# Splitting the weights three pieces ahead from the twelfth piece on

**Trace summary.** One profiled execution on the slowest core, in us unless ns is written; L12 is line 12 of the kernel. 1 busy time (PEld: TensorE's weight loads), 2 busy tenths in 40 slices (PEclk: granted clock), 3 DMA queues, 4 the chain that ended last, 5 costly groups with the idle time before them and its releaser, 6 DMA issues.

```text
span 2549.4 us, 30085 instructions
## 1 busy us (share of the span) xinstructions
PE 2517.9 (99%) x11400; PEld 2073.1 (81%) x11400; DVE 1855.2 (73%) x2335; ACT 1259.0 (49%) x1731; POOL 3.9 (0%) x11
## 2 busy tenths in 40 slices
PE   7999999999999999999999999999999999999998
PEld 6788888888878888888888788888888888888886
DVE  8999999999877677557765667665666674456665
ACT  4445777764554444444444545554554444444443
POOL 0000000000000000000000000000000000000000
PEclk9999999999999999999999999999999999999999
DMA  9998566888946656665655554445455555555553
GB/s 383 353 344 330 215 232 216 288 299 322 359 180 228 220 211 237 245 232 205 225 208 201 183 200 174 157 182 198 181 183 197 198 200 198 197 196 189 193 198 116
DMA packets 80787, 578.23 MB, mean 227 GB/s; under 512 B 9166, under 2 KB 9462, under 8 KB 10881
## 3 DMA queue, kind: packets, MB, share of 16 engines
q1 hardware_dynamic: 79056, 567.25, 61.3%
q10 hardware_dynamic: 1074, 6.37, 0.7%
q0 software_dynamic: 512, 2.69, 0.3%
HBM read 574.15 MB, written 3.70 MB: 227 GB/s over the span
## 4 chain that ended last, share of the span: by engine, by line
PE 95%; DVE 2%; DMA 2%; ACT 1%; issue 1%; SPq 0%; DVEq 0%; ACTq 0%
PE bank L768 92%; DMA raw<-in_w_in 1%; PE bank L707 1%; DMA aside<-in_w_in 1%; DVE wlo L1659 0%; PE bank L921 0%; PE bank L969 0%; ACT whi L1092 0%; PE bank L1012 0%; PE bank L883 0%; DVE X L1652 0%; PE bank L904 0%; PE bank L1032 0%; PE bank L733 0%; PE bank L830 0%
## 5 line engine op out<-in xcount | busy, mean ns | idle before, releaser
L1659 DVE TENSOR_TENSOR wlo<-raw,whi 128x1024 fp32r<-128x1024 f32 x878 | 1063.9, 1224 | 558.3 <-ACT whi L1092 555.7
L1092 ACT ACTIVATE whi<-raw 128x1024 fp32r<-128x1024 f32 x878 | 918.8, 1059 | 910.9 <-PE bank L768 756.2
L768 PE MATMUL bank<-whi,HTh 128*128 128x512 f32 x2560 | 698.5, 394 | 11.1 <-ACT HTh L1092 4.6
L768 PE MATMUL bank<-wlo,HTh 128*128 128x512 f32 x2560 | 687.0, 390 | 0.0
L768 PE MATMUL bank<-whi,HTl 128*128 128x512 f32 x2560 | 687.0, 390 | 0.0
L768 PEld LDWEIGHTS bank<-whi,HTh 128*128 128x128 f32 x2560 | 474.1, 188 | 112.9 <-issue 9.4
L768 PEld LDWEIGHTS bank<-wlo,HTh 128*128 128x128 f32 x2560 | 481.4, 188 | 101.1
L768 PEld LDWEIGHTS bank<-whi,HTl 128*128 128x128 f32 x2560 | 480.9, 188 | 101.4
L1669 DVE CUSTOM_DVE_ANT_0 raw<-raw,GT,VECS 128x2048 f32<-128x2048 f32 x95 | 223.1, 2350 | 2.4 <-DMA raw<-in_w_ada 1.9
L768 PE MATMUL bank<-whi,ACTl 128*128 128x512 f32 x704 | 188.8, 389 | 0.0
L768 PE MATMUL bank<-whi,ACTh 128*128 128x512 f32 x704 | 188.8, 389 | 0.0
(11 more groups left out here) (243 smaller groups left out, 1187.0 us busy)
## 6 DMA issues: line engine op xcount, KB each, us to landing
raw<-in_w_in SPq DMA_DIRECT2D x126, 1024.0 KB, 5.0
raw<-in_w_ada SPq DMA_DIRECT2D x95, 1024.0 KB, 6.3
raw<-in_w_gate SPq DMA_DIRECT2D x88, 1024.0 KB, 4.8
raw<-in_w_up SPq DMA_DIRECT2D x88, 1024.0 KB, 4.8
raw<-in_w_down SPq DMA_DIRECT2D x88, 1024.0 KB, 4.8
raw<-in_w_o SPq DMA_DIRECT2D x16, 1024.0 KB, 6.9
raw<-in_w_out SPq DMA_DIRECT2D x16, 1024.0 KB, 4.8
raw<-in_w_attn_out SPq DMA_DIRECT2D x8, 1024.0 KB, 5.4
```

Source lines behind the costliest of these rows:

```text
L768: i = e.matmul(bank[2 * ch.st + t][:, :], (xl if ps == 1 else xh)[:, k, tk(t)], (lo if ps == 2 else hi)[:, j * 512:j * 512 + 512], start=c ...
L1092: return e.activation(dst, src, ACT.Copy, scale=scale)
L1659: e.tensor_tensor(lo, src, r32(hi), S_).then_inc(lo_done, 1)
```

**Timings so far.**

- median of 3 runs: 2550.99 us (2550.92 to 2551.52)
- profiled execution, its own time: 2551.26 us
- its span in the trace: 2549.4 us
- TensorE busy: 2517.9 us (99%)
- VectorE busy: 1855.2 us (73%)
- ScalarE busy: 1259.0 us (49%)
- moved by DMA: 578.23 MB, mean 227 GB/s
- mean granted TensorE clock: 0.997

**Reference program.**

```python
mod = c_act @ w_ada[l] + b_ada[l]
sh1, sc1, gt1, sh2, sc2, gt2 = jnp.split(mod[:, None, :], 6, axis=-1)
h = rms_norm(x, g_pre_mix[l]) * (1.0 + sc1) + sh1
proj = h @ w_in[l]
u_glu, q, k, v, qi, ki, wi, gates = jnp.split(proj, [OFF_1, ..., OFF_7], axis=-1)
...
```

**Patch.** The lead of the split and of the low part is two pieces up to slot 11; slot 12 takes pieces 14 and 15, and from slot 13 on each slot takes piece s + 3. Before, the slot with two pieces was 80. The place within a slot still changes at 80.

```diff
     WIDE = M["kiwi"]
+    LEAD = 12
...
     def ahead(s):
-        return [p for p in (s + AHEAD, s + AHEAD + 1) if p < NP and (p == s + AHEAD and s <= WIDE or p > s + AHEAD and s >= WIDE)]
+        return [p for p in (s + AHEAD, s + AHEAD + 1) if p < NP and (p == s + AHEAD and s <= LEAD or p > s + AHEAD and s >= LEAD)]
```

**Predicted.** The prediction took TensorE to bound the kernel between the thirteenth piece and the indexer's keys. Its terms, 1.4 + 0.5 - 0.5, gave about 1.4 us more: 2552.4 us, range 2550.0 to 2556.5.

**After the run.** Change in run time: +0.19%.

The change made the kernel a little slower: 2555.43 us (median of 21 runs, 2552.48 to 2559.69) against 2550.87 us (21 runs, 2548.27 to 2553.15). The ratio is 1.0019 with a 95% interval of [1.0014, 1.0025], so some 4.6 us. It lies within 0.2% by the medians and inside the predicted range, but 3 us above the likeliest case.

A forecast was written before the change was run, and what follows sets the result against it.

The forecast's parts named there:

- a longer lead has almost nothing to win: Between the thirteenth piece and the indexer's keys TensorE is busy 69.97 of 70 us; faster by over 0.2% had chance 0.03.
- copies and sums which free banks for TensorE move behind work on later weights: Each split copy and low part moves one slot forward, ahead of evictions TensorE needs sooner; for even pieces binding them to later transfers.
- The term of 1.4 us for VectorE's sum near 188 us: VectorE's sum would stand behind weights arriving at 186.64 us and end at 189.5, 1.4 us late, about once.
- The term of 0.5 us for ScalarE's copy: ScalarE's copy at 206.30 us would come one split, 1.0 us, later; some 0.5 us reaches the transposes behind it.
- The gain of 0.5 us at most: Buffers released sooner would win 0.5 us at most, since the DMA engines are near full.
- The rival with a clear loss: DMA no faster than its use makes evictions wait 0.7 us in some ten row groups: 2558 us; slower by over 0.2%: 0.09.

**Why the prediction was right in kind and too small in size.**

The measured outcome is a loss of some 4.6 us (2555.43 against 2550.87 us, ratio 1.0019 with an interval of 1.0014 to 1.0025). Its main cause: in slots 60 to 79 (a slot is the turn of one piece of weights) ScalarE's and VectorE's small jobs, on which TensorE's transposes wait, are placed behind the first piece of a unit of weights that has not landed yet. A unit is one transfer of 1 MB and holds two pieces; each piece needs a split copy by ScalarE, and then a subtraction by VectorE that gives its low part. With the lead of three in these slots alone the kernel lost 3.4 us; its trace loses 4.1 us there, 1.5 of them by a fall of TensorE's clock behind the wait. With the lead everywhere but the `w_ada` transfers cut to a quarter, the kernel took 2549.52 us, no more than the old order with the same cut (2550.07 us), though VectorE was about as full as before (38.10 to 39.96 us of each 40 from 100 to 220 us). So it is the landing, not the engines' load alone, that the new order runs into.

- **That a longer lead has almost nothing to win** was right. TensorE had been busy for 69.97 of 70 us from 180 to 250 us, and no variant with full transfers came out faster than the kernel before.
- **That copies and sums which free banks for TensorE move behind work on later weights, and so behind a transfer,** was right, and is the mechanism of the loss.
- **The term of 1.4 us for VectorE's sum near 188 us** came out near its size, and in part by luck. It assumed one long delay, with the sum behind a unit that lands at 186.64 us. In the trace after, that unit had landed at 183.53 us, and three small delays of some 0.3 us each came instead, at 176, 182 and 187 us, where VectorE's sum ended 0.15 us before TensorE took the bank. Only before the first of them had VectorE waited, 0.59 us, for new weights; the other two sums stood behind a reduction and a low part. From 78 to 207 us the traced loss is 0.8 us in the full change, and 1.65 and 1.8 us in two more traces with the same order there. With the lead in slots 12 to 59 alone the kernel's median was 2.0 us above, with an interval that also holds zero. With only ScalarE three ahead its trace lost nothing up to 207 us, which puts this part down to VectorE's order.
- **The term of 0.5 us for ScalarE's copy is the step that failed.** The prediction took the copy of 206.30 us, which the first transposes read, to come one split copy later, 1.0 us. That copy came at 205.06 us, and the transposes behind it, at 206.60 in place of 207.13 us, waited for nothing. It lies in an even slot, 62, where the piece three ahead is the second of a unit that has landed. What cost the time is the next small copy, which the prediction left out. In the odd slot 63 the piece three ahead is the first of the next unit. There ScalarE waited 4.77 us for the transfer, its copy for the transposes started at 211.86 in place of 208.20 us, and TensorE waited 2.52 us. A second wait of 1.04 us came at 237 us in the same way, behind a split copy that had waited 3.93 us for its transfer. The traced loss between slots 63 and 77 was 3.8 us and not 0.5.
- **The gain of 0.5 us at most** can't be told from scatter. The trace of the change is 1.29 us ahead at 78 us, but the kernel that changes nothing up to slot 60 is 0.97 us ahead at the same place, and a third, which has the full change up to there, is 0.29 us behind. The early landing at 183.53 us proves no gain either: in the trace that changes nothing up to slot 60 the same unit landed at 184.43 us.
- **The rival with a clear loss, 2558 us by some ten further waits of 0.7 us for evictions,** did not come. With ScalarE alone three ahead the kernel did take 2557.92 us, but by waits from 205 us on and a fall of the clock, and not by a wait that comes back in each block of columns.

Letting ScalarE do its small copies ahead of the split copies in slots 61 to 79 took the wait of 2.52 us away and still gave 2555.19 us: TensorE then waited for VectorE's sum (0.73 us) and product (1.22 us), and the sum stood behind the low part of the unit just landed. Behind 207 us this trace lost 2.15 us in place of 3.8, which the median does not show. So undoing one engine's order was not enough here; undoing both was not tried. What stays open is how the loss divides to better than 1 or 2 us: traced parts and medians differ by up to 1.7 us, and only one execution of each kernel has a trace.

**What to carry to other kernels.**

Where an engine takes its jobs in program order, raising the lead of a prefetch by one can move the small jobs of a slot behind one more landing. Look at the slots of each parity: here a unit holds two pieces, and the longest waits came in an odd slot, where the piece three ahead opens a new transfer. Where TensorE is already full, as it was here, a longer lead has little to give, and where the transfers arrive just in time it takes. Two ways around it suggest themselves, and neither was shown to win here: the longer lead only where the weights have landed, or the jobs that others wait for ahead of the waits on all engines that have such jobs. On ScalarE alone the second brought nothing (2555.19 against 2555.43 us). Shortening the suspected transfers and running both orders is a clean way to tell a late landing from a full engine.

**What was not expected of the hardware.**

A wait of TensorE of 2 us can cost more than itself. With the lead from slot 60 on, the granted clock was 1.00 before a wait of 2.40 us and 0.57 from 212 to 216 us behind it, and the piece there took 1.5 us longer. With ScalarE alone three ahead it was 0.50 from 212 to 214 us behind a wait of 1.95 us. In the full change a wait of 2.52 us at the same place left the clock at 1.00. The first row is of the full change, the second of the kernel with ScalarE alone three ahead (columns as in the rows by stretch above; the clock is the third from the end):

```profile
212.00:216.00 4.00, 3.51 (x19) 2.96 (x20) 3.95 (x5) 2.06 (x4) 0.00 (x0) 1.00 1.01 424
...
212.00:214.00 2.00, 2.00 (x6) 1.55 (x6) 2.00 (x4) 0.60 (x1) 0.00 (x0) 0.50 1.03 348
```

So the cost of nearly equal waits varied by some 1.5 us between traces. The Trainium skill ("TensorE: Matmul & The Clock Gate", Part 1) gives 1.2 GHz as the level of an idle array and 2.4 GHz as that of a busy one, so the 0.57 would be a mean over a stretch mostly at the lower one; the pass that took 1.85 us in place of 1.0 agrees. If the clock falls in some executions of a kernel and not in others, this would widen its spread (7.2 us over 21 runs after, 4.9 us before); that was not tried.
